# Routed experts of a decoder layer: two lists of blocks, and gate and up as three rounded products

## The chip, the cores and the metric

The kernel runs on one core of one Trainium2 chip. A core has five engines that run their own instruction streams: TensorE (PE, matrix products; PEld is its weight load), VectorE (DVE), ScalarE (ACT), GpSimd (POOL) and SyncE (SP), which here only issues transfers. They meet through semaphores. Sixteen DMA engines move data between HBM and the on-chip memory (SBUF); matrix products land in PSUM banks. Each engine takes its instructions in order, so an instruction that waits holds back all that stand behind it on its engine. The metric is the device time of one execution in microseconds (us), as a median of several.

## The reference

One layer of a hybrid decoder for 1024 prompt tokens and 8 sample tokens: an input projection, two token mixers, an output projection, and then a mixture of experts. Nearly half of the time goes to the routed experts: 64 experts, 8 chosen for each token, each a small SwiGLU (1024 to 256 for gate and up, 256 back to 1024).

```python
def swiglu(x, w_gate, w_up, w_down):
    return (jax.nn.silu(x @ w_gate) * (x @ w_up)) @ w_down

def routed_experts(h, top_i, top_w, w_gate, w_up, w_down):
    ...
    def block(args):
        tok, e = args
        return swiglu(h_pad[tok], w_gate[e], w_up[e], w_down[e])
    out = lax.map(block, (row_tok.reshape(n_blocks, MOE_BLOCK), blk_exp))
    out = out.reshape(n_rows, D) * row_w[:, None]
    return jax.ops.segment_sum(out, row_tok, num_segments=T + 1)[:T]
```

1032 tokens times 8 choices are 8256 rows, 129 for each expert on average, so many experts have a few rows past the first 128 and need a second block. All data is float32.

## The kernel before

The layer is a chain of stages, each a block of five instruction streams: conditioning, input projection (`project_in`, L426), token mixers, merge and output projection (`output_and_norm`, L1048 to L1214), `routing` (L1218 on), `experts` (L1496 on) and `final`. `routing` stores the normalised rows with their 64 routing weights in HBM (`xe_d`), writes `posm` (the place of each token in each expert's list) and `table`, with one entry for each block in the order of the experts: field 0 is the expert, field 1 the first row of the block in that expert's list. An expert with two blocks has two entries in a row.

`experts` runs one block of 128 rows after another. `blocks` (L1529) makes the loop that all engines but SP share: spans of 8 blocks behind an `If`, in each a loop over 4 pairs, in each pair two blocks behind an `If` of their own; each `If` reads the table (`entry`, L1526). For block i the engines do this:

- `place` (DVE L1716) compares a row of numbers with `posm` and makes the one-hot `oh`; `index` (PE L1622, nine small products, then DVE L1722 to L1726) turns it into a list of rows in `lists`. This runs four blocks ahead.
- The gather (POOL L1587) fetches 128 rows of `xe_d` to `xg` by that list, in two buffers. A list entry past the expert's rows points at a row of zeros.
- `turn` (PE L1631) transposes the rows; ACT (L1688) and DVE (L1730) each copy half of them from PSUM to `xT`.
- `up` (PE L1639) multiplies with gate and up side by side in `wexp`: 8 float32 products with 512 columns. ACT (L1692) takes the silu, DVE (L1738) multiplies.
- PE transposes the result `hh` (L1666), ACT copies it to `hTe` (L1700), and `down` (PE L1676) makes 4 float32 products with 512 columns.
- ACT (L1705) and DVE (L1775) each scale one half by the routing weight `wcol` into `ob`, and POOL adds it to `acc_d` in HBM by the list (L1605). An add waits until the one before it has landed.

PE's order for block i is `hh` transposes (i), `up` (i+1), `index` (i+4), `turn` (i+2), `down` (i).

The weights of an expert are 3 MB in three transfers (`load_expert`, L1486 to L1493), into one of 4 slots in `wexp`. SP issues them, once for each expert (64 times), when the expert two before has entered `up` (`entered`). SP also waits for the landing, and passes it on through `w_ok`; the slot that PE reads is the expert's number modulo 4, held in a register.

Of the kernel before, what the change touches and what calls it, by code (L numbers as in the profile page):

```python
# [13 lines left out]
ALU = mybir.AluOpType  # L14
# [38 lines left out]
AHEAD = 4  # L53
# [38 lines left out]
def layer(nc, a, o):  # L92

    with ExitStack() as top:
# [30 lines left out]
        eps = sb("eps", [P, 1])  # L125
        at = -(-nc.sbuf_base // 32) * 32
        hT = sb("hT", [P, KD, TT])
# [14 lines left out]
        NPAR = KD + 2 * CH + H + 3 * CH + CH  # L142
        par = sb("par", [P, NPAR])
        cT = sb("cT", [P, KD, CROWS])
# [223 lines left out]
        with ExitStack() as c5:  # L368
            wexp = sb("wexp", [P, RING, KD + 4, 512], ctx=c5)
            posm = sb("posm", [P, E + 1, TILES], ctx=c5)  # L370
            table = sb("table", [1, ITEMS + AHEAD, 2], I32, ctx=c5)
            total = sb("total", [1, 1], I32, ctx=c5)
            tok = sb("tok", [P, TILES, 2], BF16, ctx=c5)
            idle = sb("idle", [P, 1], ctx=c5)
            iota = sb("iota", [P, TILES * P], ctx=c5)
            next_stage()
            slot_in = [top.enter_context(nc.semaphore(f"slot_in{i}")) for i in range(RING)]
            routing(nc, a, sb, sem, banks, hT, xe_d, acc_d, posm, table, total, tok, idle, iota, wexp, slot_in)
            next_stage()
            experts(nc, a, sb, sem, banks, ident, xe_d, acc_d, posm, table, total, tok, idle, iota, wexp, slot_in)  # L380
# [709 lines left out]
def output_and_norm(nc, a, sb, sem, banks, ident, eps, mod_d, x2_d, xe_d, x_rows, mT, h2T):  # L1090

    with ExitStack() as ctx:
# [9 lines left out]
        h2 = tile("h2", [P, 2, D])  # L1102
        sqj = tile("sqj", [P, D])
# [7 lines left out]
        with nc.Block() as block:  # L1111
# [77 lines left out]
            def _(dve):  # L1189
# [6 lines left out]
                for t in range(TILES):  # L1196
# [15 lines left out]
                    s.link(dve.scalar_tensor_tensor(out=h2[0:r, t % 2, :], in0=x2[0:r, t % 2, :], scalar=st[0:r, 2:3],  # L1212
                                                    in1=c[:, 1, :], op0=ALU.mult, op1=ALU.mult))
                    dve.tensor_tensor(h2[0:r, t % 2, :], h2[0:r, t % 2, :], c[:, 2, :], ALU.add).then_inc(h2_ok, 1)  # L1214


def routing(nc, a, sb, sem, banks, hT, xe_d, acc_d, posm, table, total, tok, idle, iota, wexp, slot_in):


    with ExitStack() as ctx:  # L1220
# [32 lines left out]
        past = tile("past", [E, ITEMS + AHEAD], BF16)  # L1253
        tf = tile("tf", [1, 2, ITEMS + AHEAD])
# [9 lines left out]
        with nc.Block() as block:  # L1264
            @block.sync
            def _(sp):
                sp.dma_start(wr[:], a["w_router"].rearrange("l (k p) n -> p (l k) n", p=P)).then_inc(w_ok, 16)
                sp.dma_start(rb[:], a["router_bias"].to_broadcast([P, E])).then_inc(rb_ok, 16)
                sp.dma_start(wsh[:, :, 0:FF], a["w_sh_gate"].rearrange("l (k p) n -> p (l k) n", p=P)).then_inc(sh_in, 16)
# [620 lines left out]
```

## Time and profile before

| | us |
|---|---|
| median of 3 runs | 2433.16 (2432.16 to 2433.7) |
| profiled execution, its own time | 2433.36 |
| its span | 2431.8 |
| start of the first `up` | 1249.2 |
| first add to `acc_d` issued | 1274.96 |
| last add to `acc_d` issued | 2364.93 |
| adds, so blocks | 92 |

The profiled execution lies 0.2 us above the median and 1.6 us above its own span. From the first add to the last it is 1090.0 us for 91 steps, 11.98 us for each block. The span was cut by the profile into engine time: PE is busy for 89% of it, DVE for 32%, ACT for 18%, POOL for 13%. In the timeline an instruction has its start, its duration, its engine and line, and in brackets how long the engine had been idle and what released it. PE products overlap in the records: the next one starts before the last one's shown end, so what counts is the distance between starts.

### The profile page before, as it was taken

What the parts mean: (1) busy time and instruction counts of PE and PEld (TensorE: products, weight loads), DVE (VectorE), ACT (ScalarE), POOL (GpSimd) and SP (SyncE); (2) the same over time, 40 slices, a digit from 0 to 9 for tenths busy, and PEclk for the clock granted to TensorE, in tenths of its full rate; (3) what the DMA queues carried; (4) which work ended last, traced back from release to release, by engine and by line L of the source; (5) the groups of instructions that cost most, each with busy time, mean ns of one, the idle gap of its engine ahead of it and who ended that gap; (6) DMA issues with size and microseconds to landing.
All of it is one profiled execution on the core that took longest, in us unless ns stands there. A gap on an engine that the chain in (4) does not pass through costs nothing. (4 is left out here: it accounts for less than half of the span.)

```text
span 2431.8 us, 34914 instructions
## 1 busy us (share of the span) xinstructions
PE 2169.8 (89%) x9590; PEld 1336.3 (55%) x9592; DVE 770.7 (32%) x1738; ACT 441.7 (18%) x796; POOL 322.5 (13%) x322
## 2 busy tenths in 40 slices
PE   3899995999897996989859999999999999999980
PEld 3899995676564663447424444444444444444440
DVE  3101114433254222323123333333333333333335
ACT  4111111434012110110101111111111111111112
POOL 0101001000000000000012222222222222222210
PEclk8899998999898998988979999999999999999995
DMA  5211110111322754333149896999999778868945
GB/s 210 70 43 45 52 34 17 38 49 38 103 74 83 257 182 154 114 108 115 64 159 307 243 293 203 342 298 304 344 322 317 235 209 245 238 193 252 295 89 227
DMA packets 276014, 423.48 MB, mean 174 GB/s; under 512 B 12415, under 2 KB 208243, under 8 KB 275970
## 3 DMA queue, kind: packets, MB, share of 16 engines
q1 hardware_dynamic: 241986, 298.98, 36.2%
q0 software_dynamic: 31344, 114.38, 17.7%
q10 hardware_dynamic: 2640, 9.54, 1.0%
q8 instruction: 28, 0.46, 0.1%
q14 instruction: 16, 0.13, 0.0%
HBM read 345.37 MB, written 77.49 MB: 174 GB/s over the span
## 5 line engine op out<-in xcount | busy, mean ns | idle before, releaser
L1639 PE MATMUL bank<-wexp,xT 128*128 x1488 | 659.8, 596 | 16.0 <-issue 13.9
L1639 PEld LDWEIGHTS bank<-wexp,xT 128*128 128x128 f32 x1488 | 276.0, 190 | 334.5 <-issue 333.6
L1676 PE MATMUL bank<-wexp,hTe 128*128 x736 | 331.1, 592 | 0.0
L1605 POOL DMA_INDIRECT acc_d<-ob,ixs x92 | 145.3, 1579 | 782.4 <-DVE ob L1775 751.8
L524 PE MATMUL bank<-hT,wg 128*128 128x344 f32 x768 | 237.8, 463 | 7.5 <-ACT gst L535 7.3
L1676 PEld LDWEIGHTS bank<-wexp,hTe 128*128 128x128 f32 x736 | 132.7, 190 | 132.0 <-issue 132.0
L426 PE MATMUL bank<-hT_hi,w_hi 128*128 128x344 f32 x576 | 187.4, 325 | 14.8 <-DVE w_lo L493 14.8
L524 PEld LDWEIGHTS bank<-hT,wg 128*128 128x128 f32 x768 | 144.9, 194 | 96.6 <-ACT gst L535 16.7
L1716 DVE TENSOR_TENSOR oh<-iota,posm 128x1152 bf16 x96 | 130.4, 1358 | 203.2 <-issue 203.2
L426 PE MATMUL bank<-hT_hi,w_lo 128*128 128x344 f32 x576 | 185.4, 322 | 0.0
L426 PE MATMUL bank<-hT_lo,w_hi 128*128 128x344 f32 x576 | 184.8, 321 | 0.0
L1145 PE MATMUL bank<-wo,mT 128*128 128x512 f32 (+1 forms) x288 | 126.8, 599 | 21.2 <-DMA wo<-in_w_o 21.2
L1692 ACT ACTIVATE sg<-bank 128x256 f32<-128x256 f32 x93 | 35.7, 384 | 552.7 <-PE bank L1639 552.7
L1775 DVE TENSOR_SCALAR ob<-bank,wcol 128x512 f32<-128x512 f32 x92 | 69.1, 752 | 165.0 <-PE bank L1676 165.0
L426 PEld LDWEIGHTS bank<-hT_hi,w_hi 128*128 128x128 f32 x576 | 108.9, 189 | 14.9 <-issue 14.9
L493 DVE TENSOR_TENSOR w_lo<-w_raw,w_hi 128x1024 fp32r<-128x1024 f32 x28 | 34.3, 1225 | 260.2 <-POOL w_hi L416 260.2
L1705 ACT ACTIVATE ob<-bank,wcol 128x512 f32<-128x512 f32 x92 | 63.2, 687 | 261.2 <-PE bank L1676 261.2
L1631 PE MATMUL bank<-ident,xg 128*128 128x128 f32 x752 | 102.8, 281 | 8.7 <-DMA xg<-xe_d,ix 8.7
L1587 POOL DMA_INDIRECT xg<-xe_d,ix x95 | 93.8, 987 | 120.6 <-DVE ix L1742 76.6
L426 PEld LDWEIGHTS bank<-hT_lo,w_hi 128*128 128x128 f32 x576 | 109.3, 190 | 0.0
L426 PEld LDWEIGHTS bank<-hT_hi,w_lo 128*128 128x128 f32 x576 | 109.0, 189 | 0.0
L1145 PEld LDWEIGHTS bank<-wo,mT 128*128 128x128 f32 (+1 forms) x288 | 51.5, 181 | 90.7 <-issue 69.3
(300 smaller groups left out, 2095.7 us busy)
## 6 DMA issues: line engine op xcount, KB each, us to landing
wexp<-in_w_exp_gate SPq DMA_DIRECT2D x64, 1024.0 KB
wexp<-in_w_exp_up SPq DMA_DIRECT2D x64, 1024.0 KB
wexp<-in_w_exp_down SPq DMA_DIRECT2D x64, 1024.0 KB
wada<-in_w_ada SPq DMA_DIRECT2D x12, 2048.0 KB, 11.8
w_raw<-in_w_in SPq DMA_DIRECT2D x28, 512.0 KB, 3.8
gates_d<-gst POOLq DMA_DIRECT2D x48, 172.0 KB, 2.1
gate<-gates_d SPq DMA_DIRECT2D x16, 516.0 KB, 5.5
wg<-in_w_in SPq DMA_DIRECT2D x16, 512.0 KB, 4.0
```

The source lines that it names most:

```text
L426: last = pe.matmul(bank, stat(k), mov(k), start=(k == 0 and x == 0), stop=(k == KD - 1 and x == 2))
L524: last = pe.matmul(banks[7][:, 0:PIECE], wg[j][:, k, :], hT[:, k, n * PIECE:(n + 1) * PIECE], start=(k == 0), stop=(k == KD - 1))
L1145: last = pe.matmul(banks[2 * (t % 2) + half][0:r, :], mT[:, k, t * P:t * P + r], wo[:, k, half * 512:(half + 1) * 512], start=(k == 0), st ...
L1587: pool.indirect_dma_start(out=xg[:, b, 0:XW], out_offset=None, in_=xe_d, in_offset=bass.IndirectOffsetOnAxis(ap=ix[b][:, 0:1], axis=0)).th ...
L1605: pool.indirect_dma_start(out=acc_d, out_offset=bass.IndirectOffsetOnAxis(ap=ixs[b][:, 0:1], axis=0), in_=ob[:, b, :], in_offset=None, com ...
L1631: last = pe.transpose(banks[1 + k // 4][:, (k % 4) * P:(k % 4 + 1) * P], xg[:, b, k * P:(k + 1) * P], ident[:])
L1639: return pe.matmul(banks[0][:], xT[:, b, k, :], wexp[:, bass.ds(slot, 1), k, :].rearrange("p a n -> p (a n)"), start=(k == 0), stop=(k == ...
L1676: last = pe.matmul(banks[4 + half][:], hT[:, f, :], wexp[:, bass.ds(slot, 1), KD + 2 * f + half, :].rearrange("p a n -> p (a n)"), start=( ...
L1692: act.activation(sg[:], banks[0][:, 0:FF], ACT.Silu).then_inc(sg_ok, 1)
L1705: act.activation(ob[:, b, 0:512], banks[4][:], ACT.Copy, scale=wcol[:, b:b + 1]).then_inc(ob_ok, 1)
L1716: dve.tensor_tensor(oh[:, b, :, :], iota[:, bass.ds(c, P)].unsqueeze(1).to_broadcast([P, TILES, P]), posm[:, bass.ds(e, 1), :].rearrange(" ...
L1775: dve.tensor_scalar(ob[:, b, 512:], banks[5][:], wcol[:, b:b + 1], None, ALU.mult).then_inc(ob_ok, 1)
```

## The change

It touches `experts`, `load_expert`, the table that `routing` makes, and the order in which `output_and_norm` stores the 1024 columns of a row.

- Two lists. The first block of each expert is block i = expert i, for i from 0 to 63, at a fixed slot (i modulo 4) and fixed first row 0: 14 rounds of a plain loop of four blocks, and 8 blocks written out. The blocks past the first (numbered 64 on) follow in the loop with `If`s; only these are in the table. Each of them loads its expert's weights anew, and it is ACT that issues these three transfers at the top of the block three before.
- SP issues the loads of experts 4 to 63 when `down` of the block four before is done; it waits for no landing any more. ACT waits for the slot itself.
- Gate and up as three rounded products. ACT rounds the weights to the format F32R (`w_hi`, two instructions of 2048 columns), DVE subtracts (`w_lo`, two of 2048 columns). The rows get the same (`x_hi` on ACT, `x_lo` on DVE, two of 512 columns each). `up` is 24 products of 512 columns in place of 8. `down` stays float32.
- ACT scales both halves of `ob`; DVE scales none.
- The rows are stored with their columns in another order, so that gate and up of an expert load as one run of 8 KB for each partition in place of eight of 1 KB. `down` has runs of 4 KB as before.
- The gather skips rows past the end of the list and leaves `xg` as it was, so `xg` is cleared once.
- PE's order for block i is now `hh` transposes (i), `turn` (i+2), `up` (i+1), `index` (i+5), `down` (i).

```diff
+    for x, name in enumerate(("w_exp_gate", "w_exp_up")):
+        eng.dma_start(wexp[:, slot, x, :], a[name][0, bass.ds(e, 1)].rearrange("e (p k) n -> p (e k n)", p=P)).then_inc(landed, 16)
+    eng.dma_start(wdn[:, slot], a["w_exp_down"][0, bass.ds(e, 1)].rearrange("e (f p) n -> p (e f) n", p=P)).then_inc(landed, 16)
...
+            rounds = E // RING - 2
+            with eng.Fori(0, rounds) as r:
...
+                for q in range(RING):
+                    body(r * RING + q, q, None)
...
+            for i in range(rounds * RING, E):
+                body(i, i % RING, None)
+            with eng.Fori(0, E // SPAN) as span:
                 with eng.If(entry(eng, span * SPAN, 0, E) < E):
...
                 with sp.Fori(1, E // RING) as r:
-                    for j in range(RING):
-                        turn(r * RING + j, j)
-
-                        land(r * RING + j - 1, (j - 1) % RING, r if j else r - 1)
-                land(E - 1, RING - 1, E // RING - 1)
+                    for q in range(RING):
+                        sp.wait_ge(dn_ps, r * RING + q - (RING - 1))
+                        load_expert(sp, a, wexp, wdn, r * RING + q, q, slot_in[q])
...
+            def round_weights(q, here):
+                act.wait_ge(slot_in[q], here)
+                for g in range(2):
+                    act.activation(w_hi[:, q % 2, g, :], wexp[:, q, g, :], ACT.Copy).then_inc(whi_ok, 1)
...
+                def block_of(i, q, x):
+                    if x is not None:
+                        load_expert(act, a, wexp, wdn, entry(act, x + 3, 2, E - 1), (q + 3) % RING, slot_in[(q + 3) % RING])
...
                     act.wait_ge(h_tp, i + 1)
                     act.activation(hT[:].rearrange("p f n -> p (f n)"), banks[3][:, 0:FF], ACT.Copy).then_inc(hT_ok, 1)
+                    take(i + 2, b)
+                    round_weights((q + 2) % RING, landed(i, q, 2))
                     gate(i + 1)
-                    take(i + 2, b)
...
-                    act.activation(ob[:, b, 0:512], banks[4][:], ACT.Copy, scale=wcol[:, b:b + 1]).then_inc(ob_ok, 1)
+                    for half in range(2):
+                        act.activation(ob[:, b, 512 * half:512 * half + 512], banks[4 + half][:], ACT.Copy,
+                                       scale=wcol[:, q:q + 1]).then_inc(ob_ok, 1)
...
+                def block_of(i, q, x):
+                    take(i + 2, b)
+                    weight((q + 2) % RING, expert_of(dve, i, x, 2), gathered(i, q, 2))
+                    to_gather(i + 4, b)
+                    rest_of_weights(i + 2, (q + 2) % RING, 0)
+                    place(i + 5, 1 - b, expert_of(dve, i, x, 5), first_row(dve, i, x, 5))
                     gate(i + 1)
+                    rest_of_weights(i + 2, (q + 2) % RING, 1)
                     dve.wait_ge(added, 16 * i + 16)
                     to_add(i, b)
+                    index(i + 5, 1 - b)
```

The order of instructions, first on ACT, one block of the shared loop. Before (`xT` is half of the transposed rows, `sg` the silu):

```order
L1700 ACTIVATE hTe<-bank 128x256 [waits xT_ps]
L1691 REGISTER_ALU
L1692 ACTIVATE sg<-bank 128x256 [waits dve1]
L1686 REGISTER_ALU
L1688 ACTIVATE xT<-bank 128x512 [waits dve1,smp_hi_ok]
L1705 ACTIVATE ob<-bank,wcol 128x512 [waits hi_ok,sd_ok]
```

And now, a block of the second list, with what stands ahead of its first ACTIVATE (`wexp_hi` is `w_hi`):

```order
L1499 DMA wexp<-in_w_exp_gate 128x2048
L1499 DMA wexp<-in_w_exp_up 128x2048
L1500 DMA wexp_down<-in_w_exp_down 128x2x1024
L1732 ACTIVATE hTe<-bank 128x256 [waits ssq_ok]
L1706 ACTIVATE x_hi<-bank 128x512 [waits smp_hi_ok]
L1706 ACTIVATE x_hi<-bank 128x512
L1712 ACTIVATE wexp_hi<-wexp 128x2048 [waits slot_in3]
L1712 ACTIVATE wexp_hi<-wexp 128x2048
L1716 ACTIVATE sg<-bank 128x256 [waits xT_ps]
L1740 ACTIVATE ob<-bank,wcol 128x512 [waits mod_ps,dve1,modT_ps]
L1740 ACTIVATE ob<-bank,wcol 128x512
```

The copies of the rows moved ahead of the silu, the two rounding instructions came in between, and the second half of `ob` came to the end.

Then DVE in the same loop. Before:

```order
L1742 COPY ix<-lists 128x1
L1716 ISA
L1716 TENSOR_TENSOR oh<-iota,posm 128x1152
L1737 REGISTER_ALU
L1738 TENSOR_TENSOR hh<-sg,bank 128x256 [waits h_dve_ok]
L1730 COPY xT<-bank 128x512 [waits smp_hi_ok,dve1]
```

And now, in the first list:

```order
L1766 TENSOR_TENSOR x_lo<-bank,x_hi 128x512 [waits smp_ok]
L1776 COPY wcol<-xg 128x1
L1785 COPY ix<-lists 128x1 [waits s6ls]
L1771 TENSOR_TENSOR wexp_lo<-wexp,wexp_hi 128x2048 [waits h_dve_ok]
L1750 ISA
L1750 TENSOR_TENSOR oh<-iota,posm 128x1152
L1780 TENSOR_TENSOR hh<-sg,bank 128x256 [waits xn_ok]
L1771 TENSOR_TENSOR wexp_lo<-wexp,wexp_hi 128x2048 [waits h_dve_ok]
```

`oh`, which PE's `index` waits for, stood near the head of DVE's block; now it stands behind the copies of the rows and the first half of the weights' rest.

Last PE, from `up` to `down`. Now:

```order
L1667 MATMUL bank<-wexp_hi,x_lo 128x512
L1644 REGISTER_ALU
L1648 MATMUL bank<-tok,oh 128x2 [waits s6ls,s6oh]
L1648 MATMUL bank<-tok,oh 128x2 x8
L1695 MATMUL bank<-wexp_down,hTe 128x512 [waits mod_ok,modT_ok]
L1695 MATMUL bank<-wexp_down,hTe 128x512 x3
```

`turn`, which stood between `index` and `down`, has gone ahead of `up`; `index` still stands ahead of `down`.

## Rows read from the trace of the kernel before

**Rows 1.** The page: span and instructions.
```profile
span 2431.8 us, 34914 instructions
```

**Rows 2.** Timeline of POOL, the adds: start, duration, engine, line, [idle].
```profile
1274.96 1.63 POOL L1605 DMA_INDIRECT acc_d<-ob,ixs  x1 [11.67 <-issue]
...
1356.95 1.58 POOL L1605 DMA_INDIRECT acc_d<-ob,ixs  x1 [8.48 <-DVE ob L1775]
1370.34 1.58 POOL L1605 DMA_INDIRECT acc_d<-ob,ixs  x1 [8.76 <-DVE ob L1775]
...
2364.93 1.58 POOL L1605 DMA_INDIRECT acc_d<-ob,ixs  x1 [8.50 <-DVE ob L1775]
```

**Rows 3.** Timeline of PE over one block.
```profile
1775.09 0.38 PE L1666 MATMUL bank<-ident,hh 128*128 128x128 f32 x2
1775.31 7.03 PE L1639 MATMUL bank<-wexp,xT 128*128 x16
1782.18 0.37 PE L1622 MATMUL bank<-tok,oh 128*128 128x2 bf16 x9
1782.41 1.07 PE L1631 MATMUL bank<-ident,xg 128*128 128x128 f32 x8
1783.32 3.60 PE L1676 MATMUL bank<-wexp,hTe 128*128 x8
1786.76 0.38 PE L1666 MATMUL bank<-ident,hh 128*128 128x128 f32 x2
```

**Rows 4.** Timeline of PE in the input projection: F32R products with 344 columns.
```profile
159.73 0.32 PE L426 MATMUL bank<-hT_lo,w_hi 128*128 128x344 f32 x1
...
162.87 0.32 PE L426 MATMUL bank<-hT_hi,w_hi 128*128 128x344 f32 x1
```

**Rows 5.** Timeline of ACT at the end of a block.
```profile
1786.96 0.69 ACT L1705 ACTIVATE ob<-bank,wcol 128x512 f32<-128x512 f32 x1 [2.84 <-PE bank L1676]
1788.10 0.38 ACT L1700 ACTIVATE hTe<-bank 128x256 f32<-128x256 f32 x1 [0.45 <-issue]
```

**Rows 6.** Groups by form: shape, xcount | busy us, mean ns | idle before.
```profile
L1688 ACT ACTIVATE xT<-bank 128x512 f32<-128x512 f32 x94 | 56.1, 597 | 105.0 <-PE bank L1631 105.0
L1061 ACT ACTIVATE gate<-gate 128x2064 f32<-128x2064 f32 x8 | 15.4, 1922 | 94.1 <-DMA gate<-gates_d 94.1
L493 DVE TENSOR_TENSOR w_lo<-w_raw,w_hi 128x1024 fp32r<-128x1024 f32 x28 | 34.3, 1225 | 260.2 <-POOL w_hi L416 260.2
L1716 DVE TENSOR_TENSOR oh<-iota,posm 128x1152 bf16 x96 | 130.4, 1358 | 203.2 <-issue 203.2
```

**Rows 7.** DMA issues: one by ACT in the last stage, one by SP.
```profile
2384.16 0.51 ACTq L1826 DMA_DIRECT2D fg<-in_final_norm_g  x1
...
1694.36 6.66 SPq L1493 DMA_DIRECT2D wexp<-in_w_exp_down  x1
```

**Rows 8.** DMA queues, 1656 to 1764: packets, MB, share; then that stretch.
```profile
q1 hardware_dynamic: 20279, 27.42, 73.3%
q0 software_dynamic: 2592, 9.73, 33.2%
1656.00:1764.00 108.00, 106.27 (x389) 52.34 (x389) 37.91 (x100) 19.08 (x37) 23.04 (x18) 1.00 1.06 344
```

**Rows 9.** DMA queues, 2400 to 2408, where rows of 4 KB move.
```profile
q10 hardware_dynamic: 495, 1.77, 56.3%
q1 hardware_dynamic: 409, 1.45, 46.4%
```

**Rows 10.** PE after idle, and granted clock (third from the right).
```profile
1261.45 1.12 PE L1639 MATMUL bank<-wexp,xT 128*128 x2 [1.63 <-issue]
1260.00:1262.00 2.00, 0.55 (x2) 0.32 (x3) 0.15 (x1) 0.38 (x1) 0.00 (x0) 1.00 0.00 0
1182.81 0.21 PE L1359 MATMUL bank<-nbb,trii 64*64 64x1 bf16 x1 [4.83 <-DVE nbb L1469]
1182.00:1184.00 2.00, 0.63 (x5) 0.43 (x5) 1.08 (x8) 0.00 (x0) 0.00 (x0) 0.50 0.00 0
```

More of the change, by code:

```diff
@@ L1496, in experts, with load_expert @@
[L1496 removed]
+                s.link(dve.tensor_scalar(tf[:, 1, :], tf[:, 0, :], 1.0, float(TILES - 1), ALU.add, ALU.min))
+                s.link(dve.tensor_scalar(table[:, :, 1], tf[:, 1, :], float(P), None, ALU.mult))
+def load_expert(eng, a, wexp, wdn, e, slot, landed):
+    for x, name in enumerate(("w_exp_gate", "w_exp_up")):
+        eng.dma_start(wexp[:, slot, x, :], a[name][0, bass.ds(e, 1)].rearrange("e (p k) n -> p (e k n)", p=P)).then_inc(landed, 16)
+    eng.dma_start(wdn[:, slot], a["w_exp_down"][0, bass.ds(e, 1)].rearrange("e (f p) n -> p (e f) n", p=P)).then_inc(landed, 16)
@@ L1500, in experts @@
+def experts(nc, a, sb, sem, banks, ident, xe_d, acc_d, posm, table, total, tok, idle, iota, wexp, wdn, w_lo, slot_in):
     with ExitStack() as ctx:
@@ L1504, in experts @@
         xg = tile("xg", [P, 2, XW + 1])
-        xT = tile("xT", [P, 2, KD, P])
+        x_hi = tile("x_hi", [P, 2, KD, P], F32R)
+        x_lo = tile("x_lo", [P, 2, KD, P], F32R)
+        w_hi = tile("wexp_hi", [P, 2, 2, KD * FF], F32R)
         oh = tile("oh", [P, 2, TILES, P], BF16)
@@ L1633, in turn, with up @@
                     last.then_inc(x_tp, 1)
-                def up(j, b, e, c):
-                    slot = e & (RING - 1)
-                    def part(k):
-                        return pe.matmul(banks[0][:], xT[:, b, k, :],
-                                         wexp[:, bass.ds(slot, 1), k, :].rearrange("p a n -> p (a n)"),
-                                         start=(k == 0), stop=(k == KD - 1))
-                    pe.wait_ge(xT_ok, 2 * j + 2)
-                    with pe.If(c < 1):
-                        pe.wait_ge(w_ok, e + 1)
-                        part(0).then_inc(entered, 1)
-                    with pe.Else():
-                        part(0)
-                    for k in range(1, KD):
-                        last = part(k)
+                def up(j, q):
+                    b = q % 2
+                    pe.wait_ge(xlo_ok, 2 * j + 2)
+                    pe.wait_ge(wlo_ok, 2 * j + 2)
+                    for k in range(KD):
+                        for n, (stat, mov) in enumerate(((x_hi, w_hi[:, b]), (x_hi, w_lo[:, q]), (x_lo, w_hi[:, b]))):
+                            last = pe.matmul(banks[0][:].rearrange("p (g n) -> p g n", g=2), stat[:, b, k, :],
+                                             mov[:, :, k * FF:(k + 1) * FF], start=(k == 0 and n == 0),
+                                             stop=(k == KD - 1 and n == 2))
                     last.then_inc(gu_ps, 1)
```

264 lines of the change are left out of this document (141 added, 123 removed).

## The prediction

> **What bounds the kernel now.** I read the page first [rows 1], then the timeline of POOL. From the first add to the last it is 2364.93 - 1274.96 = 1090.0 us for 91 steps, 11.98 us for each of 92 blocks [rows 2], 45% of the span; nearly all that the change does lies in this stretch. The timeline of PE shows what sets a step: `up` takes 1782.18 - 1775.31 = 6.87 us, `index` 0.23, `turn` 0.91, `down` 1786.76 - 1783.32 = 3.44, the `hh` transposes 0.22, and they stand without a hole: 11.67 us [rows 3]. So PE is the bound. The rest of 11.98 are steps of 13.39 us where a span of 8 is entered, against 11.64 otherwise [rows 2], and a few others. ACT and DVE have slack: ACT had been idle for 2.84 us when `down` ended [rows 5].
>
> The transfers are close behind. From 1656 to 1764 nine experts loaded in a row, 37.15 MB at 344 GB/s, with a DMA share of 1.06, and the step was 12.0 us [rows 8]. In that stretch the weights (q1) cost 0.733 x 108 / 9 = 8.8 us of all sixteen engines for each block, gather and add (q0) 0.332 x 108 / 9 = 4.0 us [rows 8].
>
> **PE after the change.** An F32R product with 344 columns starts every (162.87 - 159.73) / 20 = 0.157 us [rows 4]. With 512 columns I take 512/344 of it, 0.234 us; the lower bound is half of the 0.43 us in which one of the 16 records of `up` goes by, 0.215 [rows 3]. So `up` goes from 6.87 to 24 x 0.234 = 5.6 us (5.2 at least), and PE's own work for a block from 11.67 to 10.4 us. If PE stayed the bound, that would be 92 x 1.3 = 120 us gained. It does not, by the next sum.
>
> **The loop through ACT, DVE and PE.** I follow the new order from the end of `down` (i-1) to the end of `down` (i). ACT cannot begin the rounding for block i+2 before it has both halves of `ob` (i-1), `hTe` (i) and both halves of `x_hi` (i+2) behind it. DVE has `oh` for block i+5 behind the first half of `w_lo` (i+2). PE has `index` (i+5) ahead of `down` (i). So each step holds, in a chain:
> - PE to ACT: 1786.96 - 1786.76 = 0.20 us [rows 3, 5]
> - two halves of `ob`, 2 x 0.69 = 1.38; before, one half was on DVE [rows 5]
> - `hTe`, 0.38, and 0.1 us ahead of it [rows 5]
> - two halves of `x_hi`, 2 x 0.597 = 1.19 [rows 6]
> - first half of `w_hi`, 2048 columns: L1061 has 2064 in 1.92 us, so 1.91 [rows 6]
> - first half of `w_lo`, 2048 columns: L493 takes 1.225 us for 1024, and the step from there to the 1152 columns of L1716 is 0.133 us for 128, so 1.225 + 1024 x 0.00104 = 2.29 [rows 6]
> - `oh`, 1.36 [rows 6]
> - hand-over to PE and nine small products, 0.1 + 0.23 [rows 3]
> - `down`, 3.44 [rows 3].
>
> The sum is 12.6 us, against 11.67 for PE's work now and 10.4 for PE's work then. The hand-overs between ACT and DVE are not in it, a tenth of a microsecond each at most, as from PE to ACT with its 0.20. The second halves of `w_hi` and `w_lo` lie beside `up` and `down`: DVE's large instructions of a block are 2 x 0.69 + 2 x 2.29 + 1.36 = 7.3 us [rows 6], which leaves 5 us for the small ones. Nor does this loop care how fast `up` is: PE will stand idle after it for 12.6 - 10.4 = 2.2 us, waiting for `oh`. **First list:** 12.6 us a step.
>
> **Do the transfers keep up?** With longer runs the weights cost less: where runs of 4 KB move, 3.22 MB took (0.563 + 0.464) x 8 = 8.2 us of engine time, 392 GB/s, so a load of 3.15 MB is 8.0 us [rows 9]; at the old rate, 27.42 / 79.2 = 346 GB/s, it is 9.1 [rows 8]. With 4.0 for gather and add, and 1.06 as capacity, a step needs 11.3 us, 12.3 at the old rate. Both are under 12.6. The load for block i+2 is issued when `down` (i-2) is done and needed 3.3 us after `down` (i-1), so it has 12.6 + 3.3 = 15.9 us. That hides it, with little to spare; its price if not is a rival.
>
> **Second list.** The 28 blocks past the 64 first ones had no load before; now each loads, and ACT issues it between `ob` and `hTe`. The read of the table behind the `If` is already in the 0.45 us that ACT stood before `hTe` [rows 5]. What is new is a second read, at a guess as long as the first, some 0.5 us, and three issues. One on ACT takes 0.51 us [rows 7], so 1.5 for three; one on SP, behind a full queue of 1 KB pieces, 6.66 us [rows 7]. I take 0.5 to 0.6 each, since the new pieces are few and the queue has 14 us to drain, and allow 1.3 for the last. ACT's instruction stream runs ahead of its datapath by the 1.38 us of `ob`, which covers the `If` and part of the read. So the loop grows by about 1.9 us (0 at least; three slow issues, 5): **14.5 us** a step. Behind the issues stand `hTe`, `x_hi` and the rounding; PE waits for them through `oh`, idle for 14.5 - 10.4 = 4.1 us. Three blocks at the end of the first list issue loads too, without an `If`: 13.8 us each.
>
> The page "DMA: Bandwidth & Descriptors" of the Trainium skill (section "Issuing engines are not separate DMA queues") says that issuing takes time of the sequencer that is usually small beside the transfer, and (section "Anatomy of one DMA") some 50 ns for the dispatch. By that, an estimate from the page, the issues would be hidden behind `ob`, and the second list would cost 28 x 1.5 = 42 us less than by the 0.51 us that each issue shows here [rows 7]; I go by the row.
>
> **What costs next to nothing.** Clearing `xg` (2178 columns on POOL, in place of 2) delays the first `oh` by a microsecond or two, once; the first two `place` save their table reads. The reordered store of the rows is one strided add of 1024 columns on DVE per tile, beside PE's work; its tail may cost 1 us. The smaller table saves less than 1. I set 1 us for all. Were the strided add twice as long, 9 x 1.2 us would be the most.
>
> **Sum.** 60 x 12.6 + 3 x 13.8 + 28 x 14.5 = 756 + 41 + 406 = 1203, and 4 entries of a span at 13.39 - 11.64 = 1.75 make 1210 us [rows 2]. Before it was 1090: 120 more, and 1. On the profiled execution's own 2433.4 us that gives 2554; the median stands 0.2 us under it, so **2554 us**, 5% slower.
>
> **Rivals.**
> - A, **the clock of PE falls.** After 1.63 us of idle the granted clock was 1.00, the level of 2.4 GHz; after 4.83 it was 0.50, 1.2 GHz [rows 10]. The 2.2 us of the first list are nearer to the former, the 4.1 of the second nearer to the latter. At half clock `down` takes 6.9 us, in the loop: 28 x 3.5 = 98 more, 2652.
> - B, **the loop does not close**, since work overlaps that I have put in a row, and PE and the transfers set the step: 63 x 11.4 + 28 x 10.7 + 7 = 1025, 65 less than before: 2370, faster. It decides in one place, whether PE waits at `index`; for it speaks that every engine's own work is under 10.5 us, against it that each link above is an order on one engine or a semaphore.
> - C, **loads land late.** 93 loads in place of 64, at the old rate and behind gather and add: 12.3 us of transfer a step leaves no time to recover, and steps of 13.3 would give 63 x 0.7 = 44 more, 2598. The slip of SP's issues to 6.66 us shows such a jam [rows 7]; the longer runs speak against it.
> - D, **ACT is held at its issues** as SP is at its last one now [rows 7]: 28 x 4 = 112 more, 2666.
> - E, gains and losses cancel: steps of 11.7 and 12.5 us, where the issues are hidden and `ob` overlaps `x_hi`, within 5 us of before.
>
> **Chances.** Forecast 0.52, its own range 2525 to 2595 (steps 0.3 us off, second list 1 us off). A 0.16, C 0.12, D 0.06, B 0.10, E 0.04. The range leaves out B, E and the far end of D: 2495 to 2665. Faster than by 0.2% (5 us, what a measurement of this kernel can tell) 0.11, same 0.02, slower 0.87.
>
> **What will show it.** After the change, PE's longest waits must be at `index`, for DVE's `oh`, 2 us or so each; ACT's rounding should follow `x_hi` without a wait for a slot (C if it does); the distance between adds should be 12.6 us in the first list and 14.5 in the second; `up` 5.6 us. A granted clock under 1.00 in the second list would be A. If PE has no waits, B. The prediction is wrong above all if ACT reaches the rounding sooner than 3.3 us after `down`.

## The result, and the profile after

The changed kernel takes **2598.27 us** (median of 4 runs, 2594.23 to 2599.66) against 2432.67 us for the kernel before, measured beside it. The ratio is 1.0675, with a 95% interval of 1.0659 to 1.0691: 6.75% slower. The prediction said 2554 us with a range of 2495 to 2665. The sign, the place and the range were right; the time came out 44 us above the forecast.

| | before, us | after, us |
|---|---|---|
| profiled execution, its own time | 2433.36 | 2594.23 |
| its span | 2431.8 | 2592.7 |
| first add to last add | 1090.0 | 1252.8 |
| the rest of the span | 1341.8 | 1339.9 |
| step, first list (63 steps) | | 12.63 |
| step, second list (28 steps) | | 16.32 |

So 162.8 us came in between the adds, and 1.9 us went elsewhere. The page of the changed kernel, span and first part (busy time, share, number of instructions), against [rows 1]:

```profile
span 2592.7 us, 31823 instructions
## 1 busy us (share of the span) xinstructions
PE 2139.1 (83%) x10344; PEld 1499.4 (58%) x10345; DVE 1159.9 (45%) x1933; ACT 861.4 (33%) x1170; POOL 466.5 (18%) x323
```

PE was busy for 89% before and is for 83% now: it has less to do and waits more. The timeline of POOL gives the steps, against [rows 2]; two adds without a disturbance between them are 11.94 us apart here:

```profile
1272.50 1.63 POOL L1629 DMA_INDIRECT acc_d<-ob,ixs  x1 [8.11 <-ACT ob L1740]
...
1639.16 1.58 POOL L1629 DMA_INDIRECT acc_d<-ob,ixs  x1 [6.76 <-ACT ob L1740]
...
1651.10 1.58 POOL L1629 DMA_INDIRECT acc_d<-ob,ixs  x1 [6.61 <-ACT ob L1740]
...
2525.28 1.58 POOL L1629 DMA_INDIRECT acc_d<-ob,ixs  x1 [9.78 <-ACT ob L1740]
```

All 63 distances of the first list fall in two kinds: 48 are 13 us or less (mean 12.05), and 15 are 13.1 to 17.3 us. In the second list 3 are about 13.9 us and the other 25 between 15.3 and 17.4, most of them 16.6 to 17.2.

One undisturbed step of the first list, all engines, from `ob` to the next `ob` (rows of `up`, `hh`, `x_lo`, of the small index work and of the transfers' issues are left out). It answers to [rows 3, 5]:

```profile
1612.75 1.27 ACT L1740 ACTIVATE ob<-bank,wcol 128x512 f32<-128x512 f32 x2 [6.92 <-PE bank L1695]
...
1613.91 0.38 ACT L1732 ACTIVATE hTe<-bank 128x256 f32<-128x256 f32 x1
...
1614.17 1.10 ACT L1706 ACTIVATE x_hi<-bank 128x512 fp32r<-128x512 f32 x2
...
1615.12 3.75 ACT L1712 ACTIVATE wexp_hi<-wexp 128x2048 fp32r<-128x2048 f32 x2
...
1617.11 2.29 DVE L1771 TENSOR_TENSOR wexp_lo<-wexp,wexp_hi 128x2048 fp32r<-128x2048 f32 x1 [0.88 <-ACT wexp_hi L1712]
...
1619.32 1.35 DVE L1750 TENSOR_TENSOR oh<-iota,posm 128x1152 bf16<-128x1152 f32 x1
...
1620.80 0.38 PE L1648 MATMUL bank<-tok,oh 128*128 128x2 bf16 x9 [1.49 <-DVE oh L1750]
...
1621.04 3.68 PE L1695 MATMUL bank<-wexp_down,hTe 128*128 128x512 f32 x8
...
1624.84 1.27 ACT L1740 ACTIVATE ob<-bank,wcol 128x512 f32<-128x512 f32 x2 [5.10 <-DMA acc_d<-ob,ixs]
```

Read it from top to bottom, on three engines in turn: each row starts within about 0.15 us of the end of the one above it (`wexp_lo` of the end of the first of the two `wexp_hi`), and the last row is the first one again, 12.09 us later. This is the loop of the prediction. The row of `index` (L1648) says that PE had been idle for 1.49 us and that DVE's `oh` ended it. The last row names an add as releaser where the first names `down`. In the code `ob` of block i waits for the adds up to i-2 only, and POOL issues the add of i-1 (here at 1614.91) after that of i-2 has landed; so no add can have held it, and what it waited for is `down`, which ended 0.12 us before. Steps whose row names the one or the other are equally long, and POOL's adds themselves wait for `ob` 89 times and for a landing once.

The second list, one step of the chain:

```profile
2297.73 1.27 ACT L1740 ACTIVATE ob<-bank,wcol 128x512 f32<-128x512 f32 x2 [8.73 <-PE bank L1695]
2299.32 0.34 ACTq L1499 DMA_DIRECT2D wexp<-in_w_exp_gate  x1
2299.76 0.40 ACTq L1499 DMA_DIRECT2D wexp<-in_w_exp_up  x1
...
2300.24 0.40 ACTq L1500 DMA_DIRECT2D wexp_down<-in_w_exp_down  x1
2300.76 0.39 ACT L1732 ACTIVATE hTe<-bank 128x256 f32<-128x256 f32 x1 [1.76 <-issue]
...
2307.65 0.40 PE L1648 MATMUL bank<-tok,oh 128*128 128x2 bf16 x9 [3.36 <-DVE oh L1750]
...
2307.91 6.72 PE L1695 MATMUL bank<-wexp_down,hTe 128*128 128x512 f32 x8
```

From `ob` to `hTe` it is 3.03 us where the first list has 1.16: the issues and the read of the table add 1.87 us. PE then stands for 3.36 us before `index`, and after that `down` takes 6.72 us in place of 3.68. The next view says why: engine time by stretch, with the granted clock third from the right (1.00 is 2.4 GHz, 0.50 is 1.2 GHz).

```profile
1700.00:1800.00 100.00, 87.82 (x417) 59.55 (x416) 65.81 (x106) 53.77 (x68) 35.60 (x17) 0.98 0.98 332
2100.00:2200.00 100.00, 79.37 (x306) 49.17 (x304) 49.80 (x78) 39.02 (x48) 24.20 (x12) 0.81 0.73 241
2308.00:2314.00 6.00, 6.00 (x9) 2.41 (x8) 2.66 (x6) 0.00 (x0) 0.00 (x0) 0.50 0.67 232
```

The third row is the `down` shown above: half clock for its whole length. This is rival A. In the first list the clock fell in 12 of the 15 long steps, and `down` then took 5.1 to 6.5 us. Right before nine of these twelve falls a load was late; the late loads are the last line of the waits below.

Next the view of waits: engine and line, what it waited for, total us, number, longest.

```profile
PE bank L1648 <- DVE oh L1750: 221.0, 95, 9.1
...
DVE wexp_lo L1771 <- ACT wexp_hi L1712: 67.9, 63, 3.5
...
ACT wexp_hi L1712 <- DMA wexp_down<-in_w_exp_down: 10.8, 12, 2.5
```

Last the two DMA queues from 1700 to 1800, against [rows 8] (packets, MB, share of sixteen engines):

```profile
q1 hardware_dynamic: 4540, 25.66, 68.4%
q0 software_dynamic: 2311, 7.50, 29.4%
```

The two queues are busy for 98% together, close to full. In the waits, PE's at `index` is the long one, as predicted. ACT's rounding waits for a load 12 times, 0.2 to 2.5 us each. In a sum of waits 10.8 us look like nothing; an experiment below shows that they are not.

### The profile page after: what moved, and what is told of

It reads as the page before. It is cut to its first block and busy times, and to the rows that moved or that the text cites. A ratio compares the mean times of both kernels' runs of the same rounds, so it can differ in the third digit from the quotient of the medians.

```text
span 2592.7 us, 31823 instructions
## 1 busy us (share of the span) xinstructions
PE 2139.1 (83%) x10344; PEld 1499.4 (58%) x10345; DVE 1159.9 (45%) x1933; ACT 861.4 (33%) x1170; POOL 466.5 (18%) x323
## 5 line engine op out<-in xcount | busy, mean ns | idle before, releaser
L1771 DVE TENSOR_TENSOR wexp_lo<-wexp,wexp_hi 128x2048 fp32r<-128x2048 f32 x188 | 430.4, 2290 | 71.0 <-ACT wexp_hi L1712 67.9
L1695 PE MATMUL bank<-wexp_down,hTe 128*128 128x512 f32 x736 | 421.1, 725 | 0.0
L1712 ACT ACTIVATE wexp_hi<-wexp 128x2048 fp32r<-128x2048 f32 x188 | 351.0, 1929 | 15.7 <-DMA wexp_down<-in_w_exp_down 10.8
L1667 PE MATMUL bank<-wexp_hi,x_hi 128*128 128x512 f32 x744 | 303.0, 407 | 1.0 <-DVE wexp_lo L1771 1.0
L1667 PE MATMUL bank<-wexp_hi,x_lo 128*128 128x512 f32 x744 | 294.6, 396 | 0.0
L1667 PE MATMUL bank<-wexp_lo,x_hi 128*128 128x512 f32 x744 | 294.0, 395 | 0.0
L1695 PEld LDWEIGHTS bank<-wexp_down,hTe 128*128 128x128 f32 x736 | 163.0, 233 | 180.8 <-issue 180.8
L1609 POOL DMA_INDIRECT xg<-xe_d,ix x96 | 235.8, 2457 | 166.6 <-DVE ix L1785 110.0
L1648 PE MATMUL bank<-tok,oh 128*128 128x2 bf16 x873 | 37.1, 165 | 221.0 <-DVE oh L1750 221.0
L1648 PEld LDWEIGHTS bank<-tok,oh 128*128 128x128 bf16 x873 | 29.0, 99 | 262.6 <-issue 168.2
L1667 PEld LDWEIGHTS bank<-wexp_hi,x_hi 128*128 128x128 f32 x744 | 140.8, 189 | 30.0 <-issue 1.2
L1667 PEld LDWEIGHTS bank<-wexp_lo,x_hi 128*128 128x128 f32 x744 | 141.1, 190 | 28.6
```

Of the source, the lines that this page charges most:

```text
L1609: pool.indirect_dma_start(out=xg[:, b, 0:XW], out_offset=None, in_=xe_d, in_offset=bass.IndirectOffsetOnAxis(ap=ix[b][:, 0:1], axis=0), bo ...
L1648: last = pe.matmul(banks[6 + b][:, 0:2], oh[:, b, t, :], tok[:, t, :], start=(t == 0), stop=(t == TILES - 1))
L1667: last = pe.matmul(banks[0][:].rearrange("p (g n) -> p g n", g=2), stat[:, b, k, :], mov[:, :, k * FF:(k + 1) * FF], start=(k == 0 and n = ...
L1695: last = pe.matmul(banks[4 + half][:], hT[:, f, :], wdn[:, q, f, half * 512:half * 512 + 512], start=(f == 0), stop=(f == FF // P - 1))
L1712: act.activation(w_hi[:, q % 2, g, :], wexp[:, q, g, :], ACT.Copy).then_inc(whi_ok, 1)
L1771: dve.tensor_tensor(w_lo[:, q, g, :], wexp[:, q, g, :], w_hi[:, q % 2, g, :], ALU.subtract).then_inc(wlo_ok, 1)
```

## The experiments

My theory was: the loop through ACT, DVE and PE closes at PE's `index` and sets the step; ACT's issues lie in it in the second list; and the granted clock, falling in PE's gaps, puts time on top. Four kernels tested this, each the changed kernel with one edit. All were run on one chip beside the kernel before (2433.69 us there).

**Cutting the loop on DVE.** `place` goes to the head of DVE's block. It needs nothing that the block makes.

```diff
                 def block_of(i, q, x):
                     b = q % 2
+                    place(i + 5, 1 - b, expert_of(dve, i, x, 5), first_row(dve, i, x, 5))
                     take(i + 2, b)
...
                     rest_of_weights(i + 2, (q + 2) % RING, 0)
-                    place(i + 5, 1 - b, expert_of(dve, i, x, 5), first_row(dve, i, x, 5))
                     gate(i + 1)
```

> Edit: in DVE's block, `place` (the one-hot `oh` for block i+5) moves from behind the first half of `w_lo` to the head of the block; nothing else. Loop theory (the step is the chain end of `down`, `ob`, `hTe`, `x_hi`, `w_hi`, `w_lo`, `oh`, `index`, `down`): the chain is cut, PE no longer waits at `index`, its idle gap goes and with it the fall of the granted clock. Then the transfers set the step: weights at the 375 GB/s of this stretch 8.4 us, gather and add 3.6 us, over a capacity of 1.06, 11.4 us in the first list, 11.8 in the second. Adds from first to last: 60 x 11.4 + 31 x 11.8 + 7 = 1057 us in place of 1252.8, so about 2400 us. Rival (transfers are the wall already at the present step of 12.05 us): steps stay at 12.05 and, without the ACT path, 12.5 in the second list: adds 1113 us, 2458 us. Rival (clock falls for a reason of its own, not from this gap): steps of 14 to 17 us remain in the second list, over 2520 us.

Measured: **2381.16 us** (2379.4 to 2382.49), ratio to the kernel before 0.9786 [0.9769, 0.9802]. One moved instruction is worth 217 us. The adds span 1039.2 us, with 11.45 us a step in the first list and 11.36 in the second, where I had expected 11.8; so the time is 19 us under the 2400 that I had named. Its waits:

```profile
POOL acc_d L1629 <- DMA acc_d<-ob,ixs: 535.8, 82, 8.6
...
ACT wexp_hi L1712 <- DMA wexp_down<-in_w_exp_down: 257.9, 84, 5.9
...
DVE wexp_lo L1771 <- ACT wexp_hi L1712: 188.9, 76, 5.3
```

A stretch of its first list, by engine as above (the last two numbers are DMA share and GB/s):

```profile
1400.00:1500.00 100.00, 93.75 (x455) 64.00 (x453) 70.60 (x117) 56.41 (x71) 27.79 (x18) 1.00 1.02 363
```

And its DMA queues in the same stretch:

```profile
q1 hardware_dynamic: 4962, 27.85, 69.9%
q0 software_dynamic: 2548, 8.41, 32.5%
```

PE's wait for `oh` is gone but for the start (14.7 us in all, against 221.0 in the changed kernel), the clock is 1.00 in this stretch and falls once in the whole loop, and in place of PE's wait ACT waits for the weights 84 times. The larger line, adds that wait for the add before, holds nobody up: in this run no `ob` on ACT and no copy on DVE is released by an add. The queues together are busy for 102% at 363 GB/s. That points to the transfers as the new bound; it is tested below.

**More work for PE.** Transposes into unused columns fill PE's gap before `index`, 12 in the first list and 28 in the second. They compute nothing that is read, and can only cost time unless the clock is the matter.

```diff
-                def index(j, b, later=True):
-                    pe.wait_ge(oh_ok, j + 1)
+                def index(j, b, later=True, fill=0):
...
+                    for n in range(fill):
+                        pe.transpose(banks[6 + b][:, 256:384], ident[:], ident[:])
+                    pe.wait_ge(oh_ok, j + 1)
...
-                    index(i + 5, 1 - b)
+                    index(i + 5, 1 - b, fill=12 if x is None else 28)
```

> Edit: work is added. Between `up` and `index` PE makes transposes of the identity into unused columns of the bank that `index` will write: 12 in the first list, 28 in the second, about 1.3 and 3.1 us, so that PE's idle gap is filled and nothing else changes. Theory of the clock (the steps of 14 to 17 us are steps of 12.05 and 13.8 us in which PE's clock fell because it had idled before `index`): the long steps go. 63 x 12.06 + 28 x 13.85 + 5 = 1153 us of adds in place of 1252.8, so 2498 us. Rival (the long steps come from a late transfer or from the loop's branches, and the clock only follows): within 5 us of 2598.

Measured: **2526.01 us** (2522.94 to 2528.21), ratio 1.0382 [1.0365, 1.0399]. With some 1500 instructions more it is 72 us faster than the changed kernel. In the second list the gap is filled, and `down` is back at full clock, as the timeline of PE shows:

```profile
2303.61 3.22 PE L1647 MATMUL bank<-ident 128*128 128x128 f32 x28
...
2307.01 0.38 PE L1650 MATMUL bank<-tok,oh 128*128 128x2 bf16 x9 [0.18 <-DVE oh L1752]
...
2307.24 3.68 PE L1697 MATMUL bank<-wexp_down,hTe 128*128 128x512 f32 x8
```

The step there is 14.07 us in place of 16.32, 28 x 2.25 = 63 of the 72 us. The first list hardly gained: 12.48 in place of 12.63. There, 13 steps of 13.2 to 15.4 us remained, although the clock fell in two of them only. The timeline of ACT in one of these:

```profile
1583.03 3.72 ACT L1714 ACTIVATE wexp_hi<-wexp 128x2048 fp32r<-128x2048 f32 x2 [1.81 <-DMA wexp_down<-in_w_exp_down]
```

And the waits of this kernel, with more of them than in the changed kernel:

```profile
ACT wexp_hi L1714 <- DMA wexp_down<-in_w_exp_down: 20.9, 19, 2.0
```

The time came out 28 us above what I had expected, and this is what sent me back to the loads.

**SP issues the loads of the second list.** SP has its own loop with the same `If`s, and waits for `down` of the block four before; ACT's three issues go.

```diff
 # SP, behind the loads of the first list
+                for x in range(RING - 1):
+                    sp.wait_ge(dn_ps, E + x - 3)
+                    load_expert(sp, a, wexp, wdn, entry(sp, x, 2, E - 1), x, slot_in[x])
...
+                                with sp.If(entry(sp, x, 0, E) < E):
+                                    sp.wait_ge(dn_ps, x + E)
+                                    load_expert(sp, a, wexp, wdn, entry(sp, x + 3, 2, E - 1), (q + 3) % RING,
+                                                slot_in[(q + 3) % RING])
 # ACT, block_of
-                    if x is not None:
-                        load_expert(act, a, wexp, wdn, entry(act, x + 3, 2, E - 1), (q + 3) % RING, slot_in[(q + 3) % RING])
...
```

> Edit: the loads of the second list are issued by SP, by the same table and with the same wait as in the first list (`down` of the block four before), in place of ACT. Theory (ACT's issues stand in the loop for 1.5 us of each step of the second list): ACT reaches `hTe` 1.5 us earlier, the step without a fallen clock goes from 13.85 to 12.3 us, and the gap of PE from 3.3 to 1.7 us, so that the clock falls in fewer steps, as in the first list, where the mean is 12.64: 28 x (16.33 - 12.9) = 96 us less, 2502 us. If the issues were hidden behind `ob` there is no change, and only if the clock alone were at fault would 28 x 2.4 = 67 us stay.

Measured: **2493.85 us** (2484.9 to 2495.38), ratio 1.0235 [1.0215, 1.0254]: 104 us less than the changed kernel. The second list has 12.79 us a step in place of 16.32. In the timeline of ACT the gap of 1.76 us ahead of `hTe` is gone:

```profile
2209.08 1.27 ACT L1751 ACTIVATE ob<-bank,wcol 128x512 f32<-128x512 f32 x2 [7.27 <-PE bank L1711]
...
2210.24 0.38 ACT L1743 ACTIVATE hTe<-bank 128x256 f32<-128x256 f32 x1
```

The undisturbed step falls from 13.86 to 12.07 us, 28 x 1.79 = 50 us, about what the issues took; the rest, some 50 us, is clock, which falls in 7 of the 28 steps in place of 25. PE's gap is 1.5 us there in undisturbed steps, in place of 3.3.

**Two lists with float32 products.** Both lists, the stored column order, the loads and all orders of the changed kernel stay; `up` is 8 float32 products again, and ACT and DVE round no weights.

```diff
-        x_hi = tile("x_hi", [P, 2, KD, P], F32R)
+        x_hi = tile("x_hi", [P, 2, KD, P])
...
-                        for n, (stat, mov) in enumerate(((x_hi, w_hi[:, b]), (x_hi, w_lo[:, q]), (x_lo, w_hi[:, b]))):
-                            last = pe.matmul(banks[0][:].rearrange("p (g n) -> p g n", g=2), stat[:, b, k, :],
-                                             mov[:, :, k * FF:(k + 1) * FF], start=(k == 0 and n == 0),
-                                             stop=(k == KD - 1 and n == 2))
+                        last = pe.matmul(banks[0][:].rearrange("p (g n) -> p g n", g=2), x_hi[:, b, k, :],
+                                         wexp[:, q, :, k * FF:(k + 1) * FF], start=(k == 0), stop=(k == KD - 1))
...
-                    round_weights((q + 2) % RING, landed(i, q, 2))
...
-                    take(i + 2, b)
...
-                    rest_of_weights(i + 2, (q + 2) % RING, 0)
...
-                    rest_of_weights(i + 2, (q + 2) % RING, 1)
```

> Edit: the two lists, the new loads, layout, gather and orders stay, but gate and up are 8 float32 products again on the unrounded rows and weights: no `w_hi`, `w_lo` and `x_lo`; ACT copies both halves of the rows, PE waits for the slot. Theory (the loss is the rounding's chain; the two lists themselves cost little): PE sets the step with its 11.7 us without a gap and at full clock, the transfers with 11.4 us lie under it; 60 x 11.7 + 31 x 11.9 + 7 = 1078 us of adds, so about 2423 us, 10 us under the kernel before, since the branches of the first list go. Rival (the 29 further loads and ACT's issues are the loss): steps stay at 12.05 in the first list and 13.9 or more in the second, 1150 us, 2495 us.

Measured: **2400.82 us** (2399.27 to 2402.4), ratio 0.9862 [0.9846, 0.9879]. So all of the change but the rounding gains 33 us, and the rounding, ordered as it was, cost 197. (I had expected 2423: the adds span 1065 us in place of 1078, and 6 us less than before went outside them.) Steps are 11.70 and 11.72 us in the two lists, PE's own work as in [rows 3], without the 13.39 us at each entry of a span [rows 2]. In a stretch of the second list PE is never idle, although ACT issues the loads there too:

```profile
2100.00:2200.00 100.00, 100.00 (x369) 49.50 (x368) 25.00 (x79) 25.84 (x52) 26.16 (x18) 1.00 0.99 333
```

**The open points** after these four: is it really the place where the loop closes, and not DVE's order as such; are the transfers the bound at 11.4 us; and where do the long steps of the first list come from. Four more kernels went together on one chip (the kernel before: 2434.59 us there).

**Cutting the loop on PE.**

```diff
                     up(i + 1, (q + 1) % RING)
-                    index(i + 5, 1 - b)
...
                     last.then_inc(dn_ps, 1)
+                    index(i + 5, 1 - b)
```

> The changed kernel with the nine products of index(i+5) on PE moved behind `down` (i). This cuts the loop on PE's side: `down` no longer stands behind the one-hot of block i+5. Theory (the loop through ACT, DVE and PE sets the step, and the place where it closes is PE's wait at `index`): the same as cutting it on DVE's side, steps of 11.4 us by the transfers in both lists, 2375 to 2390 us. Rival (what helped in the kernel with `place` moved ahead was something else on DVE, such as the earlier gather): 2500 or more.

Measured: **2389.39 us** (2387.98 to 2392.21), ratio 0.9814 [0.9798, 0.9831]. DVE's order is that of the changed kernel, with `oh` behind the rounding, and 209 us are gained all the same. It is the closing that costs, not either engine's order by itself. Steps are 11.42 and 11.74 us.

**Cut on DVE, and SP issues the loads.** The edits of the first and the third experiment together.

> `place` (i+5) at the head of DVE's block as in e1_place_first, and SP in place of ACT issues the loads of the second list. Theory (with the loop cut, transfers bound both lists, and ACT's issues are off the path): within 6 us of e1_place_first, 2375 to 2387 us. Rival (ACT's three issues still stand in the path of the second list): 28 x 1.5 = 42 us less, 2340.

Measured: **2375.47 us** (2374.21 to 2378.55), ratio 0.976 [0.9743, 0.9776], the fastest of the kernels here that compute the reference's output: 59 us under the kernel before, beside which it ran. It is 6 us under the first experiment, which ran on another chip, and the intervals of the two ratios overlap. With 11.36 us the second list has the same step as there (11.36). So the three issues that cost 104 us in the loop cost next to nothing once it is cut.

**Cut on DVE, with shorter loads.** From expert 4 on, and in the second list, only the first half of `down`'s weights is loaded.

```diff
-def load_expert(eng, a, wexp, wdn, e, slot, landed):
+def load_expert(eng, a, wexp, wdn, e, slot, landed, parts=1):
...
-    eng.dma_start(wdn[:, slot], a["w_exp_down"][0, bass.ds(e, 1)].rearrange("e (f p) n -> p (e f) n", p=P)).then_inc(landed, 16)
+    down = a["w_exp_down"][0, bass.ds(e, 1)].rearrange("e (f p) n -> p (e f) n", p=P)
+    eng.dma_start(wdn[:, slot, 0:parts], down[:, 0:parts]).then_inc(landed, 16)
```

> e1_place_first, but from expert 4 on (first list) and in the whole second list only half of an expert's `down` weights is loaded, 2.62 MB in place of 3.15 MB for a block; the products then use what another expert left there, so the output is not the reference's. Nothing else is changed. Theory (with the loop cut, transfers set the step of 11.4 us): a load costs 0.8 us less a block, ACT stops waiting for the slot, and PE's own work, 10.4 to 10.6 us, takes over: 2300 to 2320 us. Rival (the step of 11.4 us is a chain of waits on the engines or of the adds): 2375 to 2385 us, as e1_place_first.

Measured: **2309.34 us** (2307.46 to 2310.73), 72 us under the first experiment. Steps are 10.45 us in the first list and 10.92 in the second. Between 1700 and 1800 PE is busy for the whole time:

```profile
1700.00:1800.00 100.00, 100.00 (x498) 70.10 (x497) 78.30 (x123) 64.59 (x80) 31.66 (x20) 1.00 1.03 357
```

In the waits, ACT's for loads is a fifth of what it was:

```profile
ACT wexp_hi L1713 <- DMA wexp_down<-in_w_exp_down: 50.9, 54, 2.2
```

Less to load, and nothing else, makes the step 1 us shorter: so the transfers were the bound at 11.4 us. 10.45 us is about the 10.4 us of PE's own work that the prediction worked out. But the transfers end close to it: the queues are still full (share 1.03), and from their shares in this stretch a block needs 6.8 us for the load and 3.9 for gather and add, over 1.03 again 10.4 us. The shorter load saves 1.2 us a block, not the 0.8 that I had written. Why the second list stays at 10.92 was not looked into.

**The changed kernel with shorter loads.** The same edit of `load_expert`, all else as changed.

> The changed kernel with the same shorter loads: from expert 4 on and in the second list only half of the `down` weights, so the output is not the reference's. Theory: in the first list most of the 15 steps of 13.4 to 17.3 us begin with a load that lands 0.2 to 2.5 us late at ACT's rounding; PE then stands idle that much longer, and the granted clock falls on top of it. With shorter loads these steps go back to 12.1 us: 63 x (12.64 - 12.1) = 34 us less, 2564 us, while the second list stays at 16.3 us a step. Rival (the clock falls from the gap of 1.5 us alone, one block in four): 2590 to 2600 us, with as many long steps.

Measured: **2562.29 us** (2559.67 to 2564.82), 36 us under the changed kernel. The first list has 12.12 us a step in place of 12.63, and among its first 52 steps none is long; the second list has 16.30, as before. The waits have no entry any more for ACT's rounding on a load, while PE still waits for `oh`:

```profile
PE bank L1649 <- DVE oh L1751: 208.1, 95, 9.1
...
DVE wexp_lo L1772 <- ACT wexp_hi L1713: 54.9, 63, 0.9
```

And this is how a long step began in the changed kernel, in the timeline:

```profile
1411.63 3.72 ACT L1712 ACTIVATE wexp_hi<-wexp 128x2048 fp32r<-128x2048 f32 x2 [1.61 <-DMA wexp_down<-in_w_exp_down]
...
1417.27 0.40 PE L1648 MATMUL bank<-tok,oh 128*128 128x2 bf16 x9 [3.25 <-DVE oh L1750]
...
1417.53 6.47 PE L1695 MATMUL bank<-wexp_down,hTe 128*128 128x512 f32 x8
```

A load 1.61 us late lengthened PE's gap from 1.5 to 3.25 us; the clock fell, `down` took 2.79 us more, and the step was 16.71 us. In all, 36 us went with loads that had been late by 10.8 us in sum. Two long steps of the changed kernel (13.9 us each) had a fall of the clock behind a gap of 1.6 us and no late load right before it; they went too, and why is open. The third fall without a late load lies at the end of the first list, where ACT issues loads, and there two falls remain. In the second list the clock falls as before.

## Why the prediction was right, and where its sizes were off

**The loop.** Right as a mechanism: the undisturbed step is a chain of exactly the links named, PE waits at `index` for `oh`, and cutting the chain at either end gives back over 200 us. Its size was put 0.5 us too large, 12.58 against 12.09. By links, predicted and measured (from start to start in the rows above):

| link | predicted | measured |
|---|---|---|
| two halves of `ob` | 1.38 | 1.16 |
| `hTe` with its hand-over | 0.48 | 0.26 |
| two halves of `x_hi` | 1.19 | 0.95 |
| first `w_hi` | 1.91 | 1.99 |
| first `w_lo` | 2.29 | 2.21 |
| `oh` and hand-over | 1.46 | 1.48 |
| `index` | 0.23 | 0.24 |
| `down` and hand-over | 3.64 | 3.80 |

The first three, all on ACT, are 0.68 us shorter than I said, and `down` gives 0.16 back. I had added shown durations. An ACTIVATE that waits for nothing starts before the shown end of the one ahead of it: the two `ob` of 0.685 us go by in 1.27 us, not 1.37, and `hTe` starts 0.11 us before the second one's end. The Trainium skill says the same in "ScalarE: Activation LUTs" (section "What ACT_TABLE_LOAD costs"): ACTIVATEs back to back overlap by about 93 ns. DVE's 2290 ns were met to the digit.

**`up`.** 5.6 us predicted; the products start 0.233 us apart, 24 x 0.233 = 5.6. PE's gap before `index` was to be 2.2 us and is 1.5, for the same 0.5 us of the loop and small hand-overs. That a faster `up` buys nothing inside the loop was not tried by itself, but the opposite was: with 1.3 us of further work behind `up` the undisturbed step of the first list stayed at 12.0 us.

**ACT's issues.** 1.9 us predicted for reads and issues together, 1.87 measured. Each issue occupies 0.34 to 0.40 us, and what follows it starts 0.44 to 0.52 us after it, somewhat under the 0.5 to 0.6 I took. The estimate that I had made from the Trainium skill ("DMA: Bandwidth & Descriptors", sections "Issuing engines are not separate DMA queues" and "Anatomy of one DMA"), by which they would be hidden, did not hold here: SP in ACT's place saved 104 us. The estimate was mine: the page says that issuing is usually small beside the transfer, which 0.4 us is, and not that it is hidden, and it gives the 50 ns for a transfer that GpSimd issues, not ACT. With the loop cut the same edit saves some 6 us. What an issue costs is decided by whether its engine stands in the loop.

**The second list.** 14.5 us forecast, 413 us with its entries of a span. Undisturbed it has 13.86 within a span, since its loop is 0.5 us shorter too, and with the entries of a span 14.07, as the kernel with more work for PE shows, whose clock stays at 1.00 there: 394 us. It took 457 us, because rival A came true on top: the clock fell in 25 of 28 steps, for 28 x (16.32 - 14.07) = 63 us. I had A at 0.16 and 98 us, with half clock for the whole of every `down`; here `down` took 5.1 to 6.7 us in these steps. The step of the prediction that failed is the reading of [rows 10]. It compared one gap with one gap: 1.63 us kept the clock, 4.83 did not, and 4.1 was "nearer to the latter", which already argued for a higher chance than 0.16. It also took each gap alone, while here a gap returns in every block.

**The first list.** 797 us forecast for its 63 steps, 796 measured, and this is luck. The loop was 0.5 us shorter than I said, and late loads and falls of the clock gave 0.58 us back. Here rival C was at work in the small (12 late loads, where I had set 0.7 us for every step) and it called rival A. I had treated them as separate cases; they are one chain: a late load makes a gap, the gap costs clock.

**The transfers.** Predicted need 11.3 us a step, capacity 1.06. The first experiment shows 11.4: a load costs 0.699 x 100 / 8.73 steps = 8.0 us of all sixteen engines, as predicted, gather and add 3.7 us where I had 4.0, and the share tops out at 1.02 rather than 1.06. Rival B had the speed of the first list right (11.4) and that of the second too fast: 10.7 us was PE's work, but those blocks load too, and they took 11.36. So its 1025 us of adds would have been 1039, as the first experiment has. Its condition was wrong: every engine is fast enough, yet the loop closes. There are also 95 loads, not the 93 of rival C: ACT loads for three blocks past the end of the list.

**The rest.** 1 us more outside the adds was forecast, 1.9 us less came. Then 44 us over the forecast is: second list 457 - 413 = 44, first list -1, the rest -3, and 4 us between the profiled run and the median. The 44 of the second list are 63 of clock less 19 for a loop that was shorter than forecast.

## What to carry to other kernels

An instruction that another engine waits for should be placed by what it needs, not where there is room: `oh` needs nothing of its block, and standing behind 2.3 us of other work it tied three engines into one loop and turned a gain of 2% into a loss of 7%. When work of 10.4 us a block runs at 12.6, follow one step from an event to the same event of the next block, add up start to start, and look for the one link that can be cut. And do not price small waits of PE by their own length: here, where PE already stood idle in each block, loads that were late by 10.8 us in sum cost 36, by the granted clock.

## What the runs showed of the hardware

**The granted clock** fell here behind gaps of less than two microseconds. In the undisturbed steps of the first list, with a gap of 1.5 us in every block, it kept 1.00, while in two steps it fell behind 1.61 and 1.62 us; behind one gap of 3.00 us it stayed. With 3.3 us or more in each block of the second list, `down` ran at 0.50 for a part or all of its length in 25 of 28 blocks, though in 3 it kept full speed behind the same 3.3 us. The length of the last gap alone doesn't tell whether it falls.

**A gather on POOL waits for DVE.** This I had not expected, nor did it cost time here. The gather's instruction took 987 ns before. In the changed kernel, by the view of groups:

```profile
L1609 POOL DMA_INDIRECT xg<-xe_d,ix x96 | 235.8, 2457 | 166.6 <-DVE ix L1785 110.0 <-issue 43.5 <-PE bank L1657 13.1
```

Two of them in the timeline, with the DVE instruction that came after the first:

```profile
1603.29 1.04 POOL L1609 DMA_INDIRECT xg<-xe_d,ix  x1 [0.66 <-issue]
...
1603.40 2.29 DVE L1771 TENSOR_TENSOR wexp_lo<-wexp,wexp_hi 128x2048 fp32r<-128x2048 f32 x1 [1.04 <-ACT wexp_hi L1712]
...
1617.16 3.16 POOL L1609 DMA_INDIRECT xg<-xe_d,ix  x1 [0.67 <-issue]
```

The second started 0.05 us after a `w_lo` (at 1617.11, shown above) and ended 0.92 us after that one's end. Over the whole loop it is so: in the changed kernel all 16 gathers that started outside a `w_lo` took 1.04 us, and the 76 that started within one 2.79 us in the mean, only two of them, which started 0.04 us after it, 1.04. In the first experiment 64 outside took 1.04 us. With float32 products, where there is no `w_lo`, 91 of 92 took 1.03 to 1.05, and the one of 1.34 us started within `oh`, which has two SBUF inputs too. The bounds check, which is in all of these, is not the reason. The Trainium skill names a mechanism in "SBUF — State Buffer" (section "SBUF: two separate sides"): DVE with two SBUF inputs, against a GpSimd instruction that reads SBUF, or GpSimd gets their pair of ports for a whole instruction, whichever starts first, and the other waits. `w_lo` has two SBUF inputs. The rows agree with that where `w_lo` starts first. In the other order they don't show it: the gather that starts first is not held up, but neither is DVE, since the 14 `w_lo` that started within a gather took 2.28 to 2.31 us, as the others. That the ports are the reason was not tested.

**The transfers** levelled off at a share of 1.02 and 360 GB/s in the first list with the loop cut. The Trainium skill ("DMA: Bandwidth & Descriptors", section "Specifications") gives about 358 GB/s as the limit of HBM for a core. That lies near 360, but the kernel before moved 3.22 MB in the 8 us of [rows 9], 402 GB/s, so the figure is no ceiling for all traffic of this case, and the measurement decides. Which of the two, HBM or the sixteen engines, ends first in the loop was not told apart by any run here.
